# A depthwise convolution on TensorE as 64x64 tiles of the array, four at once, on permuted channels

## What was changed

The convolution no longer takes one chunk of 128 channels with full 128x128 weights. Two chunks make a group; every tap is four matmuls of 64 rows by 64 columns of the array, on partitions 0 to 63 and 64 to 127 of either chunk. Tile (i, j) reads rows 64i to 64i+63 of chunk cc+j and writes partitions 64j to 64j+63 of bank i. So channels come out exchanged between the two chunks, and the host permutes the columns of `w_mx`, the taps, the value weights and the gate weights of the values (`_mixed`), so that the convolution's output stands in the old order. The value projection `vt` writes its result back in order through a strided view. A group claims two banks before its first matmul and signals each bank at its last tap. In the list of steps the groups stand between the projection's chunks (after the fourth, sixth and eighth, and at the end; in block 0 after the third, fifth and seventh, and at the end) where the eight convolutions of a block stood behind all of its eight projections (in block 0 one behind each); the modelled length of one `conv` is 0.6 where it was 1.08.

```diff
--- before.py
+++ after.py
@@ -17,6 +17,9 @@
 BAND_END_AT = [542, 671, 801, 933]
 N_BAND = 1072
 N_TPE = 9
+CG = 64
+NG = 128 // CG
+CONV_LEN = 0.6
 
 
 
@@ -68,20 +71,26 @@
     return [s for st in steps for s in [st] + behind.get(st, [])]
 
 
+def conv_group(b, g):
+
+    return (CONV_LEN * NG, [("conv", b, g * NG + i) for i in range(NG)])
+
+
 def a_list(b):
 
     out = [(0.0, [("edge", 0)] if b == 0 else [("halo", b)] + ([("edge", 7)] if b == 7 else []))]
     if b == 0:
         for cc in range(8):
             out.append((2.0, ([("cd", cc)] if cc >= 2 else []) + [("mx", 0, cc), ("mxh", cc)] + ([("xstat", 4 + cc)] if cc in (1, 2) else [])))
-            if cc >= 1:
-                out.append((1.1, [("conv", 0, cc - 1)]))
-        out.append((1.1, [("conv", 0, 7)]))
+            if cc >= NG and cc % NG == 0:
+                out.append(conv_group(0, cc // NG - 1))
+        out.append(conv_group(0, 8 // NG - 1))
         return out
     for cc in range(8):
         out.append((1.7, [("mx", b, cc)]))
-    for cc in range(8):
-        out.append((1.1, [("conv", b, cc)]))
+        if cc >= NG + 1 and cc % NG == 1:
+            out.append(conv_group(b, cc // NG - 1))
+    out.append(conv_group(b, 8 // NG - 1))
     if b >= 4:
         out.append((0.0, [("cst", b)]))
         for cc in range(8):
@@ -155,7 +164,7 @@
 
 
 
-LENGTH = {"mx": 1.73, "conv": 1.08, "q": 0.25, "gate": 1.6, "gc": 0.7, "vt": 0.22, "cT": 0.45, "S": 0.45, "B": 0.67, "U": 0.25,
+LENGTH = {"mx": 1.73, "conv": CONV_LEN, "q": 0.25, "gate": 1.6, "gc": 0.7, "vt": 0.22, "cT": 0.45, "S": 0.45, "B": 0.67, "U": 0.25,
           "px": 1.73, "pz": 1.75, "mz": 1.75, "band": 0.35}
 
 
@@ -1553,19 +1562,28 @@
             op.then_inc(s["pe_mx"], 1)
         elif kind == "conv":
             b, cc = a
-            pe.after("act", "mx", b, cc)
-            pe.wait_ge("pool_cd", cc + 1 if b == 0 else 8)
+            if cc % NG:
+                continue
+            for i in range(1, NG):
+                bank_free(pe, "mm", 4, ("conv", b, cc + i))
+            pe.after("act", "mx", b, cc + NG - 1)
+            pe.wait_ge("pool_cd", cc + NG if b == 0 else 8)
             if b == 0:
-                pe.after("act", "mxh", cc)
+                pe.after("act", "mxh", cc + NG - 1)
                 pe.wait_ge("pool_edge", 1)
             else:
                 pe.after("pool", "halo", b)
             if b == 7:
                 pe.wait_ge("pool_edge", 2)
-            ps = mm(pe, k, *st)
-            for j in range(5):
-                op = e.matmul(ps[:], lhsT=k.CD[:, cc * 5 + j, :], rhs=k.MXT[b % 2][:, cc, j:j + 512], start=(j == 0), stop=(j == 4))
-            op.then_inc(s["pe_conv"], 1)
+            banks = [mm(pe, k, "conv", b, cc + i) for i in range(NG)]
+            for tap in range(5):
+                for i in range(NG):
+                    rows = slice(i * CG, (i + 1) * CG)
+                    for j in range(NG):
+                        op = e.matmul(banks[i][j * CG:(j + 1) * CG, :], lhsT=k.CD[rows, (cc + j) * 5 + tap, rows],
+                                      rhs=k.MXT[b % 2][rows, cc + j, tap:tap + 512], start=(tap == 0), stop=(tap == 4))
+                    if tap == 4:
+                        op.then_inc(s["pe_conv"], 1)
         elif kind == "q":
             b, cc = a
             pe.after("act", "conv", b, cc)
@@ -1610,7 +1628,8 @@
             ps = mm(pe, k, *st)
             for c4 in range(4):
                 cc = half * 4 + c4
-                op = e.matmul(ps[:, c4 * 128:(c4 + 1) * 128], lhsT=k.MXT[b % 2][:, cc, 2 + i * 128:130 + i * 128], rhs=k.BDV[:, cc, :],
+                out = ps[:].rearrange("p (a i j c) -> p a i j c", i=NG, j=NG, c=CG)[:, c4 // NG, :, c4 % NG, :]
+                op = e.matmul(out, lhsT=k.MXT[b % 2][:, cc, 2 + i * 128:130 + i * 128], rhs=k.BDV[:, cc, :].rearrange("p (i c) -> p i c", c=CG),
                               start=True, stop=True)
             op.then_inc(s["pe_vt"], 1)
         elif kind == "UU":
@@ -1785,6 +1804,11 @@
     return o
 
 
+def _mixed(a):
+
+    return np.ascontiguousarray(np.swapaxes(a.reshape((8 // NG, NG, NG, CG) + a.shape[1:]), 1, 2).reshape(a.shape))
+
+
 def _pvec(v):
     return np.ascontiguousarray(np.asarray(v, np.float32).reshape(-1, 128).T)
 
@@ -1800,11 +1824,12 @@
     w_pxT = np.ascontiguousarray(w_in0[:, 0:D].T)
     conv_w0, w_g, b_g = f(conv_w)[0], f(w_gates)[0], f(b_gates)[0]
     w4 = np.zeros((128, 32, 4), np.float32)
-    for n, w in enumerate((f(w_q)[0], f(w_k)[0], f(w_v)[0])):
+    w_v4 = _mixed(np.repeat(f(w_v)[0], 4, axis=0))[::4]
+    for n, w in enumerate((f(w_q)[0], f(w_k)[0], w_v4)):
         blocks = w.reshape(8, 32, 4, 4)
         w4[:, 8 * n:8 * n + 8, :] = np.transpose(blocks, (1, 3, 0, 2)).reshape(128, 8, 4)
-    w4[:, 24:32, :] = np.transpose(f(w_v)[0].reshape(8, 32, 4, 4), (1, 2, 0, 3)).reshape(128, 8, 4)
-    w_mx = np.ascontiguousarray(np.transpose(w_in0[:, 2 * D:3 * D].reshape(8, 128, 4, 256), (2, 1, 0, 3)))
+    w4[:, 24:32, :] = np.transpose(w_v4.reshape(8, 32, 4, 4), (1, 2, 0, 3)).reshape(128, 8, 4)
+    w_mx = np.ascontiguousarray(np.transpose(_mixed(w_in0[:, 2 * D:3 * D].T).T.reshape(8, 128, 4, 256), (2, 1, 0, 3)))
     bmask = np.kron(np.eye(32, dtype=np.float32), np.ones((4, 4), np.float32))
     tri = np.tril(np.ones((128, 128), np.float32))
     cst = np.ascontiguousarray(np.concatenate([tri.T, tri, np.ones((128, 128), np.float32), np.tril(tri, -1)], 1))
@@ -1816,8 +1841,9 @@
         dF = 1 if flip else 0
         dR = 1 - dF
         xl = x[b][::-1] if flip else x[b]
-        cw = conv_w0[::-1] if flip else conv_w0
+        cw = _mixed((conv_w0[::-1] if flip else conv_w0).T).T
         wg16 = np.concatenate([w_g[dF][:, 0:4], w_g[dR][:, 0:4], w_g[dF][:, 4:8], w_g[dR][:, 4:8]], 1)
+        wg16 = np.concatenate([wg16[0:2 * D], _mixed(wg16[2 * D:3 * D])], 0)
         wg_h = np.ascontiguousarray(np.transpose(wg16.reshape(24, 128, 16), (1, 0, 2)).reshape(128, 24 * 16))
         bias16 = np.concatenate([b_g[dF][0:4], b_g[dR][0:4], b_g[dF][4:8], b_g[dR][4:8]])
         small = np.concatenate([_pvec(f(conv_b)[0]), _pvec(f(mh_norm_w)[0]), _pvec(f(skip_w)[0]), np.ascontiguousarray(np.transpose(cw.reshape(5, 8, 128), (2, 1, 0)).reshape(128, 40)),
```

## The computation

```python
def centred_depthwise_conv(u, w, b):
    """u: (B,S,C), w: (K,C) centred taps, b: (C,)."""
    K, C = w.shape
    pad = K // 2
    y = lax.conv_general_dilated(u, w[:, None, :].astype(u.dtype), window_strides=(1,),
                                 padding=[(pad, pad)], dimension_numbers=('NWC', 'WIO', 'NWC'),
                                 feature_group_count=C)
    return y + b
...
def mlstm_branch(u, conv_w, conv_b, w_q, w_k, w_v, w_gates, b_gates, mh_norm_w, skip_w):
    c = jax.nn.silu(centred_depthwise_conv(u, conv_w, conv_b))
    q = headwise(c, w_q)
    k = headwise(c, w_k)
    v = headwise(u, w_v)
    qkv = jnp.concatenate([q, k, v], axis=-1).astype(jnp.float32)
    gates = jnp.einsum('bsc,ncg->nbsg', qkv, w_gates.astype(jnp.float32)) + ...
    ...
    h = h_fwd + h_bwd            # mlstm_chunkwise in both directions, chunks of 128, 4 heads of 256
    ...
    out = h * mh_norm_w.astype(jnp.float32) + skip_w.astype(jnp.float32) * c.astype(jnp.float32)
    return out.astype(u.dtype)

def reference(...):
    u = rms_norm(h, norm_in_g[l])
    proj = jnp.einsum('bsd,de->bse', u, w_in[l])
    pool_x, pool_z, m_x, m_z = jnp.split(proj, [D_POOL, 2 * D_POOL, 2 * D_POOL + D_MLSTM], axis=-1)
    y_pool = pool_mixer(pool_x, pool_w[l], pool_scale[l]) * jax.nn.silu(pool_z)
    y_m = mlstm_branch(m_x, ...) * jax.nn.silu(m_z)
    h = h + jnp.einsum('bse,ed->bsd', jnp.concatenate([y_pool, y_m], axis=-1), w_out[l])
    return rms_norm(h, norm_out_g)
```

## The kernel as it stood

| | |
|---|---|
| time, median of 3 runs | 751.48 us (748.32 to 759.98) |
| profiled execution, slowest core's span | 758.4 us (core 3; the eight cores' spans 741.9 to 758.4) |
| mean granted TensorE clock, medians of the dies | 0.982 and 0.976 |
| PE (TensorE matmul) busy | 680.0 us, 90%, 5268 matmuls |
| PEld (weight load) busy | 429.8 us, 57% |
| DVE (VectorE) busy | 418.7 us, 55% |
| ACT (ScalarE) busy | 381.9 us, 50% |
| POOL (GpSimd) busy | 272.7 us, 36% |
| DMA | 111.83 MB, mean 147 GB/s |

### One profiled run, no edit

One profiled execution on the slowest core, in us unless ns is written; L12 is line 12 of the kernel. 1 busy time (PEld: TensorE's weight loads), 2 busy tenths in 40 slices (PEclk: granted clock), 3 DMA queues, 4 the chain that ended last, 5 costly groups with the idle time before them and its releaser, 6 DMA issues.

```text
span 758.4 us, 16684 instructions; the slowest of 8 cores (741.9 to 758.4 us)
## 1 busy us (share of the span) xinstructions
PE 680.0 (90%) x5268; PEld 429.8 (57%) x5268; DVE 418.7 (55%) x979; ACT 381.9 (50%) x668; POOL 272.7 (36%) x337
## 2 busy tenths in 40 slices
PE   5899999999898698978868879999999999999886
PEld 4556555564555355535547546666666666666452
DVE  5434454334537566737636675555464756566663
ACT  5475464856568357547644434543444334444431
POOL 4563030303053143246055053233444444333581
PEclk8799999999999799989989999999999999999998
DMA  8737893949739924957967763767566566466522
GB/s 247 234 112 138 199 176 65 188 107 170 208 105 180 230 66 112 206 142 127 212 150 147 118 164 75 141 156 151 123 156 136 159 116 162 132 152 151 118 85 83
DMA packets 85893, 111.83 MB, mean 147 GB/s; under 512 B 45408, under 2 KB 58848, under 8 KB 84272
## 3 DMA queue, kind: packets, MB, share of 16 engines
q1 hardware_dynamic: 79840, 100.01, 53.8%
q0 software_dynamic: 5968, 10.76, 10.7%
HBM read 77.02 MB, written 34.62 MB: 147 GB/s over the span
## 4 chain that ended last, share of the span: by engine, by line
PE 63%; DMA 10%; POOL 8%; DVE 7%; issue 6%; ACT 3%; SPq 1%; DVEq 0%; POOLq 0%; ACTq 0%
PE ps_mm L1551 14%; PE ps_mm L1762 12%; PE ps_mm L1719 12%; DMA SR_s<-sb_sr 7%; PE ps_mm L1567 6%; PE ps_mm L1707 4%; POOL sb_tt L1006 3%; POOL sb_ym L1014 3%; PE ps_bb L1658 2%; DVE sb_tt L1452 2%; PE ps_pd L1671 2%; DMA sb_ut<-sb_xn 2%; DMA sb_wst<-w_mx 2%; PE ps_bb L1655 1%; DVE sb_cs L1413 1%
## 5 line engine op out<-in xcount | busy, mean ns | idle before, releaser
L1551 PE MATMUL ps_mm<-sb_ut,sb_w_mx 128*128 128x512 bf16 (+1 forms) x512 | 125.0, 394 | 11.0 <-DMA sb_ut<-sb_xn 5.6
L1413 DVE SCALAR_TENSOR_TENSOR sb_cs<-sb_cs,sb_gd,ps_pd 128x257 f32<-128x257 f32 x224 | 97.8, 479 | 33.5 <-PE ps_pd L1671 31.5
L1174 ACT ACTIVATE sb_cb<-sb_cs,sb_gd 128x514 bf16<-128x514 f32 x120 | 84.9, 717 | 14.9 <-DVE sb_cs L1413 12.4
L1551 PEld LDWEIGHTS ps_mm<-sb_ut,sb_w_mx 128*128 128x128 bf16 x512 | 50.1, 101 | 67.1 <-issue 19.4
L1567 PE MATMUL ps_mm<-sb_mxt,sb_cd 128*128 128x512 bf16 x320 | 78.4, 379 | 8.3 <-DVE sb_sr L1381 5.9
L1113 ACT ACTIVATE sb_mxt<-ps_mm 128x512 bf16<-128x512 f32 (+1 forms) x64 | 37.8, 595 | 81.5 <-PE ps_mm L1551 81.3
L1472 DVE TENSOR_TENSOR sb_oo<-ps_mm,sb_oo 128x512 f32<-128x512 f32 x32 | 22.1, 692 | 88.8 <-PE ps_mm L1762 88.8
L1006 POOL TENSOR_TENSOR sb_tt<-sb_tt,sb_c 128x1024 f32<-128x1024 f32 x12 | 25.6, 2130 | 116.1 <-DVE sb_tt L1452 116.1
L1762 PE MATMUL ps_mm<-sb_w_out,sb_ym 128*128 128x512 bf16 x256 | 60.5, 379 | 4.9 <-POOL sb_ym L1014 4.9
L1707 PE MATMUL ps_mm<-sb_w_px,sb_utp 128*128 128x512 bf16 x240 | 58.4, 387 | 5.4 <-DVE sb_sr L1381 5.4
L1762 PE MATMUL ps_mm<-sb_w_out,sb_ypt 128*128 128x512 bf16 x256 | 60.5, 379 | 0.2 <-ACT sb_spz L1197 0.2
(11 more groups left out here) (182 smaller groups left out, 1309.2 us busy)
## 6 DMA issues: line engine op xcount, KB each, us to landing
sb_xt<-xl SPq DMA_DIRECT2D x32, 512.0 KB, 6.7
sb_oo<-xl SPq DMA_DIRECT2D x16, 512.0 KB, 3.9
out<-sb_oo SPq DMA_DIRECT2D x15, 512.0 KB, 2.7
HF_s<-sb_hf SPq DMA_DIRECT2D x14, 512.0 KB, 9.5
sb_hf<-HF_s SPq DMA_DIRECT2D x14, 512.0 KB, 8.2
VAR_s<-sb_var SPq DMA_DIRECT2D x16, 257.0 KB, 4.7
sb_wst<-w_mx SPq DMA_DIRECT2D x4, 1024.0 KB, 17.1
UT_s<-sb_ut SPq DMA_DIRECT2D x8, 512.0 KB, 5.9
```

The source lines that it names most:

```text
L1174: e.activation(out=k.CB[T % 2][h][:, :, :], in_=k.CS[h][:, :, :], func=AF.Copy, scale=k.GD[:, T - 16, 4 * d + h:4 * d + h + 1]).then_inc(s ...
L1413: e.scalar_tensor_tensor(out=k.CS[h][:, dc, :], in0=k.CS[h][:, dc, :], scalar=scale, in1=k.PD[:, dc, 0:257], op0=ALU.mult, op1=ALU.add).th ...
L1551: op = e.matmul(ps[:, 0:n], lhsT=k.WMX[:, cc // 2, kc, (cc % 2) * 128:(cc % 2 + 1) * 128], rhs=k.UT[b % 2][:, kc, 2:2 + n], start=(kc == 0 ...
```

## On the chip

Run time went up by 1.7%.

The changed kernel takes 761.25 us (median of 4 runs, 759.6 to 768.17); the kernel before, run beside it, 750.09 us. The ratio is 1.017, interval 1.0106 to 1.0234: slower, clear of the noise; whether by more than 2% the interval leaves open. The trace of the kernel before is that of its longest timed execution (759.98 us; the other three took 748.32 to 751.48 us), so its rows make that kernel look some us slower than the ratio does.

The account below looks back on a forecast made before the run. The prediction took TensorE to bound the kernel where the change acts, busy 128.8 of 135 us from 60 to 195 us. 751.5 us less 17 (12 before 195 us, 5 after) gave 734.5; forecast 735 us, range 718 to 756.

Parts of the forecast that it names:

- Four tiles run at once, and a pair of chunks takes about half: In the convolution, a pair of chunks needs five passes in place of ten: 1.08 us less for each of 32 pairs.
- two changes between the whole array and tiles: Around each pair's convolution, switching the array to tiles and back costs 0.33 us, leaving 0.75 us saved a pair.
- The strongest other way: In the convolution, tile weight loads wait for the preceding matmul; a pair takes 2.3 to 2.5 us, time near 760 us.
- Evictions, tables and copies stay as many: Around the convolution, the number of evictions, table loads and copies does not change; no cost was set down for them.
- ScalarE, busy for 61% of the stretch: From 60 to 195 us ScalarE is busy 82.6 of 135 us, while TensorE, at 128.8, bounds the kernel.
- What TensorE gives up before 195 us comes back in full, 12 us: Sixteen pairs lie before 195 us, where nearly all the convolution's time is on the chain: 12 us come back.
- Of the sixteen pairs in the scan 40% come back, 5 us: From 195 to 360 us the chain holds 14 of the convolution's 34.6 us, so 0.4 of 12 us, 5 us.
- The granted clock: TensorE's clock where the change acts, given as 1.00 from 60 to 195 us; no term for a change of it.

## Afterwards

### Why the prediction was wrong

The main cause of the measured 1.7% is that the new order puts each block's first SiLU ahead of the previous block's last gate exponentials, so ScalarE loads its activation table 25 times in place of 17. With the SiLU of the first two chunks left out in blocks 1 to 4, which takes away these eight loads alone and leaves every step in its place, the ratio to the kernel before fell from 1.017 (1.0106 to 1.0234) to 1.0042 (1.0007 to 1.0076).

The forecast stood at 0.978 of the kernel before, 3.9 points below the 1.017 measured. The loads are 1.3 of these. Another 0.6 (1.0042 against 0.998) went when the groups were put behind all projections, where the two intervals overlap. The largest part, 2.0 points or 15 us, is a gain that did not come even there.

- **Four tiles run at once, and a pair of chunks takes about half.** Right. The prediction priced a pair at 1.08 us plus 0.33 us for two changes between the whole array and tiles, 0.75 us saved. TensorE's timeline of the changed kernel, core 5 (start, length, op, count):

```profile
86.32 1.05 PE L1645 MATMUL ps_bb<-sb_vaf,sb_ct 128*128 128x257 bf16 x8
87.30 1.27 PE L1583 MATMUL ps_mm<-sb_mxt,sb_cd 64*64 64x512 bf16 x20
88.51 1.05 PE L1645 MATMUL ps_pd<-sb_vaf,sb_ct 128*128 128x257 bf16 x8
```

  The same eight matmuls ahead of a whole-array convolution, in the kernel before:

```profile
85.88 1.05 PE L1626 MATMUL ps_bb<-sb_vaf,sb_ct 128*128 128x257 bf16 x8
86.76 1.25 PE L1567 MATMUL ps_mm<-sb_mxt,sb_cd 128*128 128x512 bf16 x5
```

  From the group's start to the next matmul's it is 1.21 us, 0.13 us over five plain passes, and the eight matmuls ahead of it take 0.98 us start to start where they took 0.88 us: 0.23 us for both changes together. Against 2.16 us for two chunks before that saves 0.85 us a pair, by 32 pairs 27 us of TensorE. "TensorEngine Tiling (Array Packing)" in the Trainium skill, section "Key Properties", says that a change of tiling mode drains the engine; the trace bears a cost out, 0.23 us in and out together, less than the 0.33 us that the prediction set down.

- **The strongest other way, a tile's weight load that waits for the matmul before it in the same rows.** It did not happen: twenty loads and matmuls fit into 1.21 us. The kernel did end slower and near the time given for that way, 760 us, but for another reason; that the number fits is luck.

- **"Evictions, tables and copies stay as many."** This step failed, and most of the slow-down comes from it. Evictions stayed at 64, table loads rose from 17 to 25, each 1.283 us, 10.3 us of ScalarE. They were in the diff: SiLU and Exp alternate once a block as long as all convolutions of a block follow the gates of the block before, and the list of steps now puts one group ahead of the last exponentials. The groups listed on the page of before held no table load; they have to be counted from the order of functions on ScalarE.

- **ScalarE, busy for 61% of the stretch, was taken as harmless.** It was busy for 82.6 of the 135 us from 60 to 195 us and had room for 10 us more on average. It did not have it where the loads fell: the gates' bank is freed by the exponential behind the load, the ring has four banks, and TensorE, whose order is fixed, stood for 2.09 us at one value projection that had no wait before. So 10.3 us of loads cost 1.3% of 750 us, about 10 us of the kernel. With the eight loads gone the same wait was 0.67 us. "ScalarE: Activation LUTs" in the Trainium skill, section "Table sets: the hidden batching unit", advises to do all work of one set of functions before switching to another; the runs agree. With the groups moved behind the last exponential, one of the four still between two projections, the ratio was 1.0023 with 17 loads. For the whole-array convolution put in the new places the ratio was 1.0172 as well, but there the places weigh more: with SiLU left out they alone still cost it 1.0 point, and the 0.7 left for the loads is within the noise.

- **What TensorE gives up before 195 us comes back in full, 12 us.** This step failed as well, and would have without the added loads. With the tiles kept and the groups behind all projections, 17 loads, the ratio was 0.998 (0.994 to 1.0027): 27 us less work for TensorE, 1 to 2 us gained, if any. Its 95% busy share before showed that it was the busiest, not that the next limit was far. In that kernel TensorE waits 8.2 us of the 148 us from 62 to 210 us for the SiLU evictions, behind a load or in the bank ring, where the kernel before waited 1.1 us. With the convolution's SiLU left out, and so 15 of the 17 loads, the same tiles in the same order came to 0.9861 (0.9807 to 0.9914) against 0.9955 (0.991 to 1.0) for the whole array: 0.9 points, 7 us, and that wait was 3.0 us. So the loads held back about 6 of these 7 us. The same run shows that the other 20 of the 27 us do not come back without the loads either; why was not isolated.

- **Of the sixteen pairs in the scan 40% come back, 5 us.** The three steps through the scan (block 4 to block 7, medians of eight cores) add up to 146.0 us before and 143.8 us after, 2.2 us less. With the groups behind all projections they are 149.9 us, 3.9 us more. Without SiLU the tiles with groups behind were 11.6 us ahead of the whole array at block 4 and 3.5 us at block 7. So the 5 us were not seen, but two things can lie behind this that no run separates. The scan's order is made again from modelled lengths. And the granted clock from 215 to 360 us differed: its median over the cores was 0.95 in that tiled kernel against 1.00 in the whole-array one, which is up to 7 us of the 145.

- **The granted clock, which the prediction took as it was.** Averaged over the cores and over the runs behind the ratios it was 0.977 in the changed kernel, 0.977 with the groups behind all projections and 0.979 with the eight loads gone, against 0.985 to 0.987 in the kernel before and 0.982 for the whole array in the new places. In 750 us, 0.9 points are at most 7 us. It can hide a part of what the tiles gain. It does not explain what the eight loads cost: 0.977 and 0.979 differ by 1 to 2 us.

What stays open: with the eight loads gone, 0.4 points (0.07 to 0.76) remain, and the groups' early places are a candidate, since with the convolution's SiLU left out they cost the whole array 1.0 point; with tiles and without SiLU they cost nothing that the intervals show. The modelled length of the convolution, 0.6 in every tiled kernel, was not put back in any run, and no run holds the clock still.

### What to carry to other kernels

When a change moves steps on a static order, write down the sequence of functions that ScalarE runs before and after, and count the places where the set changes: a moved SiLU costs two loads where it lands between exponentials. A load costs the kernel little where it falls into a gap (in the kernel before, fifteen loads of 19 us together cost 0.45 points, 3 us, with an interval that reaches from nothing to 7) and about its full length where a PSUM bank hangs behind it (eight loads of 10.3 us cost about 10). And a pass saved on the busiest engine is worth only the distance to the next limit: halve its work in one experiment with the other engine relieved and in one without before counting the whole.

### What the runs showed of the hardware

- Four 64x64 tiles of bf16, 512 columns each, on two row halves and two column halves and with four different moving operands, run as one pass: twenty in 1.21 us, where one after the other at 216 ns they would take 4.32 us (3.6 times as long).
- Changing from whole-array matmuls to tiles and back cost 0.23 us together: 0.10 us ahead of the group, 0.13 us in and behind it. A tile's weight load lasts 106 ns (median) where the whole array's lasts 97 ns, and the twenty loads of a group fit into its 1.21 us.
- A table load was 1.283 us each time on all cores of both kernels, and in the timelines the activation behind it starts 0.01 to 0.02 us after its end.
- TensorE's granted clock fell from 1.00 to 0.50 (from 2.4 to 1.2 GHz) for 3.4 us on core 5 of the changed kernel after 9.3 us in which TensorE was busy for 5.68; the kernel before, busy for 128.8 of the 135 us from 60 to 195 us, kept 1.00 there on its slowest core.
